# Eight gate panels multiplied two at a time, their matmuls alternating between two PSUM banks

## The chip, the cores and the metric

The kernel runs on one core of a Trainium2 chip. The metric is the device time of one execution in microseconds (us), as the median of several runs. TensorE (PE) multiplies, VectorE (DVE) and ScalarE (ACT) work on elements, GpSimd (POOL) and SyncE (SP) mostly issue DMAs.

## What is computed

One transformer-like block over 512 tokens and 2048 features in float32. The part that the change touches is the gate of the first mixer:

```
h = rms_norm(x) * (1.0 + scale) + shift
u, g = jnp.split(h @ w_in, 2, axis=-1)
pooled = centred_window_mean(u, w) - u          # w = 2, 4, 8, 16 by group of 512 features
y = einsum(pooled, w_grp) * pool_scale
out = (y * jax.nn.silu(g)) @ w_out
```

Behind it come the residual, three gated attention branches and the output projection. Every product is made at more than float32r precision: each operand is split into a high part and a low remainder, and three matmuls (high by high, high by low, low by high) are added in one bank.

## The kernel before

All weights come from one stream in HBM in panels of 128 x 2048 numbers. A panel is used in four **quarters** of 128 x 512. For each quarter ACT rounds the raw numbers to `w_hi` (line 409), DVE takes the remainder `w_lo` (line 419), and PE makes 4 x 3 matmuls of 512 columns (lines 425 to 427, in `tile_products`). `w_hi` and `w_lo` hold four quarters, so the split of quarter s may begin when quarter s - 4 has been used: `split_hi` waits for `w_used`, which the last matmul of each quarter raises. PE waits for `lo_ready` before each quarter. `w_raw` holds the two halves of one panel; SP loads a half (512 KB) as soon as the two quarters that were in it have been split (line 387).

The changed stage, `gate_a`, makes the first eight gate panels (`FRONT` = 8), one per PSUM bank, all eight banks open at once. The weights are stored so that the quarters come in the order needed: the outer loop `j` runs over four groups of four feature tiles of `x1` (this is h), the inner loop `o` over the eight banks, and each (j, o) is one quarter. So the stage has 32 quarters and 384 matmuls. Numbered from the start of the stream, its quarters are 104 to 135; in this text they are numbered 0 to 31 within the stage.

Nothing but program order and semaphores sets the order. ACT and DVE walk through `beats` (i, s), i from 0 to 7 and s from 0 to 3. In beat 4i + s they split quarter 4i + s + 3 and then do a piece of other work. On DVE this is, in this order: `h_low` and `turned` in the first beats (lines 1821 and 1815, which finish h); at **s = 1** `window_sums` and `window_mean` (lines 1785 to 1802), the window mean of one tile of u, with three rounds of additions for i below 4 and four from i = 4 on; at s = 3 `pooled_low` (line 1809). In i = 6 also `gated` (lines 1828 and 1834), at s = 1 and s = 2. The window work of beat (i, 1) thus stands on DVE between the splits of quarters 4i + 4 and 4i + 5.

The stage ahead, `group_a`, uses banks 0 and 1 in turn; ACT empties them (`group_out`, line 1356) and raises `acc_free[0]` and `acc_free[1]`. Behind it stands `group_b`, eight quarters with the same alternation, in which ACT and DVE also finish the gates.

Of the kernel before, what the change touches and what calls it, by code (L numbers as in the profile page):

```python
# [12 lines left out]
P = 128  # L13
# [21 lines left out]
FIRST = {}  # L35
_n = 0
for _name, _count in STAGES:
# [22 lines left out]
FRONT = KT // 2  # L60
# [3 lines left out]
RESULT = {"mem": 0, "front": 8, "pool_u": 10, "group_a": 18, "gate_a": 26, "group_b": 28, "gate_b": 36,  # L64
          "pool_out": 44, "forget": 60, "gates_1": 61, "b": 64, "a": 88, "c": 104, "gated": 112, "branch": 118,
          "out": 118 + 3 * (KT - 1)}
# [87 lines left out]
ONE = 1  # L154


def program(nc, stream, wmod, cvec, xT, memT, cols_in, const_in, dist_in, x_store, c_store, mkv_store, sig_store, silu_store, out):
    ctx = ExitStack()
    with ctx:
        def sem(name):  # L160
            return ctx.enter_context(nc.semaphore(name))
# [11 lines left out]
        def sb(name, shape, dt, at):  # L173
            return nc.alloc_sbuf_tensor_at(name, shape, dt, offset=at)
# [8 lines left out]
        w_hi = sb("w_hi", [P, 4, 4 * P], F32R, at_w + 8 * KB)  # L183
        w_lo = sb("w_lo", [P, 4, 4 * P], F32R, at_w + 16 * KB)
# [4 lines left out]
        x1_hi = sb("x1_hi", [P, KT, T], F32R, at_x1)  # L189
        x1_lo = sb("x1_lo", [P, KT, T], F32R, at_x1 + 32 * KB)  # L190
# [113 lines left out]
        bank = [ctx.enter_context(nc.psum_tensor(f"bank{n}", [P, T], F32)) for n in range(8)]  # L304
# [16 lines left out]
        hi_ready, lo_ready, w_used = sem("w_hi_ready"), sem("w_lo_ready"), sem("w_quarter_used")  # L321
# [12 lines left out]
        acc_free = [sem(f"acc{n}_free") for n in range(2)]  # L334
# [87 lines left out]
        def tile_products(bank_ap, q, k, x_hi, x_lo, kx, start, stop, tokens=T):  # L422

            hi, lo = w_hi[:, q, k * P:(k + 1) * P], w_lo[:, q, k * P:(k + 1) * P]
            nc.tensor.matmul(bank_ap[:, :tokens], hi, x_hi[:, kx, :], start=start, stop=False)  # L425
            nc.tensor.matmul(bank_ap[:, :tokens], hi, x_lo[:, kx, :], start=False, stop=False)  # L426
            return nc.tensor.matmul(bank_ap[:, :tokens], lo, x_hi[:, kx, :], start=False, stop=stop)  # L427
# [621 lines left out]
        def _(pe):  # L1049
# [35 lines left out]
            for j in range(4):  # L1085
                pe.wait_ge(hs_ready, 4 * (j + 1))
                for o in range(FRONT):
# [7 lines left out]
                    for k in range(4):  # L1095
                        mm = tile_products(bank[o], o % 4, k, x1_hi, x1_lo, 4 * j + k, j == 0 and k == 0,
                                           j == 3 and k == 3)
# [15 lines left out]
                group(grp, FIRST["group_a"] + grp, RESULT["group_a"] + 4 * grp)  # L1113
            for j in range(4):
                pe.wait_ge(h_ready, 4 * (j + 1))
                for o in range(FRONT):
                    if j == 0 and o < 2:
                        pe.wait_ge(acc_free[o], RESULT["gate_a"] // 2 + ONE)
                    pe.wait_ge(lo_ready, 4 * FIRST["gate_a"] + FRONT * j + o + 1)
                    for k in range(4):  # L1120
                        mm = tile_products(bank[o], o % 4, k, x1_hi, x1_lo, 4 * j + k, j == 0 and k == 0,
                                           j == 3 and k == 3)
                    mm.then_inc(w_used, 1)
            for grp in range(2, 4):
                group(grp, FIRST["group_b"] + grp - 2, RESULT["group_b"] + 4 * (grp - 2))
            for i in range(KT // 2):
# [1307 lines left out]
```

## Time and profile before

| | |
|---|---|
| median of 3 runs | 2146.92 us (2145.14 to 2147.25) |
| span of the profiled execution, first to last instruction | 2144.3 us |
| PE busy | 2114.5 us, 99% of the span |
| DVE busy | 1638.5 us, 76% |
| ACT busy | 920.1 us, 43% |
| the stage `gate_a` | from 282.99 to 370.03 us of the span |

The profile gives one execution, of which no other time than its span is listed; 2.6 us lie between the span and the median of the runs. In a row of instructions the figure behind the count is the busy time, then the mean in ns of one; idle time of the engine in front of an instruction is in brackets with what ended it.

### The profile page before, as it was taken

What the parts mean: (1) busy time and instruction counts of PE and PEld (TensorE: products, weight loads), DVE (VectorE), ACT (ScalarE), POOL (GpSimd) and SP (SyncE); (2) the same over time, 40 slices, a digit from 0 to 9 for tenths busy, and PEclk for the clock granted to TensorE, in tenths of its full rate; (3) what the DMA queues carried; (4) which work ended last, traced back from release to release, by engine and by line L of the source; (5) the groups of instructions that cost most, each with busy time, mean ns of one, the idle gap of its engine ahead of it and who ended that gap; (6) DMA issues with size and microseconds to landing.
All of it is one profiled execution on the core that took longest, in us unless ns stands there. A gap on an engine that the chain in (4) does not pass through costs nothing.

```text
span 2144.3 us, 35680 instructions
## 1 busy us (share of the span) xinstructions
PE 2114.5 (99%) x12168; PEld 1835.5 (86%) x12168; DVE 1638.5 (76%) x2684; ACT 920.1 (43%) x1581; POOL 76.9 (4%) x145
## 2 busy tenths in 40 slices
PE   7899999999999999999999999999999999999999
PEld 6788888788887999999998888888787888888999
DVE  6887877775667888888886666666868776777887
ACT  6434454433335444444444444444545444223433
POOL 0000000000000000000000000000000000010000
PEclk9999999999999999999999999999999999999999
DMA  9766432565544343343333222222222223665543
GB/s 381 266 243 234 178 96 97 208 219 191 177 144 132 123 144 128 121 142 131 119 105 119 89 88 88 88 90 87 70 81 78 89 89 121 205 213 181 193 142 109
DMA packets 85935, 310.76 MB, mean 145 GB/s; under 512 B 9765, under 2 KB 12213, under 8 KB 77505
## 3 DMA queue, kind: packets, MB, share of 16 engines
q1 hardware_dynamic: 71568, 258.24, 35.6%
q0 software_dynamic: 11520, 46.68, 6.2%
q10 hardware_dynamic: 2738, 4.47, 0.6%
q8 instruction: 59, 0.97, 0.2%
q14 instruction: 50, 0.41, 0.1%
HBM read 284.41 MB, written 24.94 MB: 144 GB/s over the span
## 4 chain that ended last, share of the span: by engine, by line
PE 83%; DVE 6%; ACT 3%; DVEq 3%; DMA 2%; issue 1%; ACTq 0%
PE bank L425 18%; PE bank L427 18%; PE bank L426 18%; PE bank L1172 9%; PE bank L1174 9%; PE bank L1173 9%; DVE w_lo L419 2%; ACT w_hi L409 1%; PE bank L554 1%; PE bank L585 1%; DMA w_raw<-stream 1%; DMA front_raw<-stream 1%; PE bank L567 1%; DVEq L414 1%; ACT probs L637 1%
## 5 line engine op out<-in xcount | busy, mean ns | idle before, releaser
L425 PE MATMUL bank<-x_hi,w_hi 128*128 128x512 f32 x2000 | 789.1, 395 | 3.6 <-ACTq L1357 1.2
L427 PE MATMUL bank<-x_hi,w_lo 128*128 128x512 f32 x2000 | 779.1, 390 | 0.0
L426 PE MATMUL bank<-x_lo,w_hi 128*128 128x512 f32 x2000 | 778.6, 389 | 0.0
L419 DVE TENSOR_TENSOR w_lo<-w_raw,w_hi 128x512 fp32r<-128x512 f32 x468 | 324.2, 693 | 315.6 <-ACT w_hi L409 286.6
L409 ACT ACTIVATE w_hi<-w_raw 128x512 fp32r<-128x512 f32 x468 | 295.9, 632 | 572.4 <-PE bank L427 477.0
L425 PEld LDWEIGHTS bank<-x_hi,w_hi 128*128 128x128 f32 x2000 | 375.4, 188 | 94.4 <-issue 8.9
L1172 PE MATMUL bank<-x_hi,pw_hi 128*128 128x256 f32 x1568 | 444.0, 283 | 0.8 <-issue 0.7
L1173 PE MATMUL bank<-x_lo,pw_hi 128*128 128x256 f32 x1568 | 443.7, 283 | 0.0
L1174 PE MATMUL bank<-x_hi,pw_lo 128*128 128x256 f32 x1568 | 443.7, 283 | 0.0
L427 PEld LDWEIGHTS bank<-x_hi,w_lo 128*128 128x128 f32 x2000 | 375.4, 188 | 79.6
L426 PEld LDWEIGHTS bank<-x_lo,w_hi 128*128 128x128 f32 x2000 | 375.7, 188 | 75.4 <-issue 0.2
L1172 PEld LDWEIGHTS bank<-x_hi,pw_hi 128*128 128x128 f32 x1568 | 301.0, 192 | 1.5 <-issue 1.1
L1173 PEld LDWEIGHTS bank<-x_lo,pw_hi 128*128 128x128 f32 x1568 | 301.0, 192 | 0.0
L1174 PEld LDWEIGHTS bank<-x_hi,pw_lo 128*128 128x128 f32 x1568 | 301.0, 192 | 0.0
L1467 ACT ACTIVATE pw_hi<-w_sum 128x1024 fp32r<-128x1024 f32 x112 | 118.9, 1061 | 188.1 <-PE bank L1174 156.6
L1964 DVE TENSOR_TENSOR pw_lo<-w_sum,pw_hi 128x1024 fp32r<-128x1024 f32 x112 | 137.3, 1225 | 16.1 <-issue 10.6
L1467 ACT ACTIVATE pw_hi<-pw_raw 128x1024 fp32r<-128x1024 f32 x84 | 89.1, 1061 | 137.5 <-PE bank L1174 133.2
L1964 DVE TENSOR_TENSOR pw_lo<-pw_raw,pw_hi 128x1024 fp32r<-128x1024 f32 x84 | 102.9, 1225 | 13.2 <-issue 6.3
L1639 DVE CUSTOM_DVE_ANT_0 wmod<-wmod,c_rows 128x2048 f32<-128x2048 f32 x48 | 109.8, 2287 | 0.0
L637 ACT ACTIVATE probs<-probs,neg_max 128x256 f32<-128x256 f32 (+3 forms) x112 | 57.1, 510 | 41.7 <-DVE neg_max L707 41.7
L1976 DVE TENSOR_TENSOR w_sum<-pw_raw,pw_raw 128x1024 f32<-128x1024 f32 x56 | 68.6, 1226 | 7.8 <-issue 5.3
L409 ACT ACTIVATE w_hi<-front_raw 128x512 fp32r<-128x512 f32 x64 | 40.5, 632 | 66.1 <-PE bank L427 57.3
(214 smaller groups left out, 1840.5 us busy)
## 6 DMA issues: line engine op xcount, KB each, us to landing
w_raw<-stream SPq DMA_DIRECT2D x234, 512.0 KB, 3.7
pw_raw<-stream SPq DMA_DIRECT2D x112, 512.0 KB, 4.6
wmod<-w_mod_rows SPq DMA_DIRECT2D x32, 1024.0 KB, 6.7
front_raw<-stream SPq DMA_DIRECT2D x16, 1024.0 KB, 9.0
wmod<-w_mod_rows POOLq DMA_DIRECT2D x16, 1024.0 KB, 5.2
sig_store<-logits POOLq DMA_DIRECT2D x45, 256.0 KB, 2.5
sig_back<-sig_store SPq DMA_DIRECT2D x8, 768.0 KB, 5.9
gate_sig<-sig_store SPq DMA_DIRECT2D x7, 768.0 KB, 5.8
```

Of the source, the lines that this page charges most:

```text
L409: nc.scalar.activation(w_hi[:, q, :], raw_quarter(s), ACT.Copy).then_inc(hi_ready, 1)
L419: nc.vector.tensor_tensor(w_lo[:, q, :], raw_quarter(s), w_hi[:, q, :].bitcast(F32), ALU.subtract).then_inc(lo_ready, 1)
L425: nc.tensor.matmul(bank_ap[:, :tokens], hi, x_hi[:, kx, :], start=start, stop=False)
L426: nc.tensor.matmul(bank_ap[:, :tokens], hi, x_lo[:, kx, :], start=False, stop=False)
L427: return nc.tensor.matmul(bank_ap[:, :tokens], lo, x_hi[:, kx, :], start=False, stop=stop)
L637: nc.scalar.activation(seg, seg, ACT.Exp, bias=neg_max[:, k:k + 1], scale=-1.0, accum_out=den[:, k:k + 1]).then_inc(exp_done, 1)
L1172: nc.tensor.matmul(to, hi, x_hi[:, 2 * k + odd, tokens], start=k == 0, stop=False)
L1173: nc.tensor.matmul(to, hi, x_lo[:, 2 * k + odd, tokens], start=False, stop=False)
L1174: mm = nc.tensor.matmul(to, lo, x_hi[:, 2 * k + odd, tokens], start=False, stop=k == 7)
L1467: nc.scalar.activation(pw_hi[f.slot][:, :], source[:, :], ACT.Copy).then_inc(pw_hi_ready, 1)
L1639: nc.vector.tensor_tensor_reduce(out=wmod_sb[slot][:, :], in0=wmod_sb[slot][:, :], in1=c_rows[:, :], scale=1.0, scalar=0.0, op0=ALU.mult, ...
L1964: nc.vector.tensor_tensor(pw_lo[f.slot][:, :], source[:, :], pw_hi[f.slot][:, :].bitcast(F32), ALU.subtract).then_inc(pw_lo_ready, 1)
```

## The change

Only PE's program in `gate_a` changes. The banks are taken in pairs (o, o + 1). Within a pair each high-by-high, high-by-low and low-by-high matmul is made for one bank and then for the other. The number and the shapes of the matmuls and weight loads are the same. PE waits for both quarters of a pair before the first matmul of the pair, at the start of the stage also for both `acc_free` semaphores, and the two `w_used` increments of a pair are raised by its last two matmuls.

```diff
-                for o in range(FRONT):
+                for o in range(0, FRONT, 2):
                     if j == 0 and o < 2:
-                        pe.wait_ge(acc_free[o], RESULT["gate_a"] // 2 + ONE)
-                    pe.wait_ge(lo_ready, 4 * FIRST["gate_a"] + FRONT * j + o + 1)
+                        for n in range(2):
+                            pe.wait_ge(acc_free[n], RESULT["gate_a"] // 2 + ONE)
+                    pe.wait_ge(lo_ready, 4 * FIRST["gate_a"] + FRONT * j + o + 2)
                     for k in range(4):
-                        mm = tile_products(bank[o], o % 4, k, x1_hi, x1_lo, 4 * j + k, j == 0 and k == 0,
-                                           j == 3 and k == 3)
-                    mm.then_inc(w_used, 1)
+                        hi, lo = [[w[:, (o + n) % 4, k * P:(k + 1) * P] for n in range(2)] for w in (w_hi, w_lo)]
+                        kx, start, stop = 4 * j + k, j == 0 and k == 0, j == 3 and k == 3
+                        for n in range(2):
+                            nc.tensor.matmul(bank[o + n][:, :], hi[n], x1_hi[:, kx, :], start=start, stop=False)
+                        for n in range(2):
+                            nc.tensor.matmul(bank[o + n][:, :], hi[n], x1_lo[:, kx, :], start=False, stop=False)
+                        for n in range(2):
+                            mm = nc.tensor.matmul(bank[o + n][:, :], lo[n], x1_hi[:, kx, :], start=False, stop=stop)
+                            if k == 3:
+                                mm.then_inc(w_used, 1)
```

**Where `group_a` ends and `gate_a` begins**, on PE (x2 is the operand of `group_a`, x1 that of `gate_a`). Before:

```order
1275 L426 MATMUL bank1<-x2_lo_61,w_hi_50 128x512
1276 L427 MATMUL bank1<-x2_hi_60,w_lo_51 128x512
1277 L425 MATMUL bank0<-x1_hi_58,w_hi_50 128x512 [waits w_lo_ready,acc0_free,h_ready]
1278 L426 MATMUL bank0<-x1_lo_59,w_hi_50 128x512
1279 L427 MATMUL bank0<-x1_hi_58,w_lo_51 128x512
```

And now:

```order
1276 L427 MATMUL bank1<-x2_hi_60,w_lo_51 128x512
1277 L1125 MATMUL bank0<-x1_hi_58,w_hi_50 128x512 [waits acc1_free,w_lo_ready,acc0_free,h_ready]
1278 L1125 MATMUL bank1<-x1_hi_58,w_hi_50 128x512
1279 L1127 MATMUL bank0<-x1_lo_59,w_hi_50 128x512
1280 L1127 MATMUL bank1<-x1_lo_59,w_hi_50 128x512
1281 L1129 MATMUL bank0<-x1_hi_58,w_lo_51 128x512
```

The wait for bank 1 has moved from the thirteenth matmul of the stage to its first, directly behind the matmul that fills bank 1.

**Where one quarter ends and the next begins**, on PE. Before, with a wait after every twelve matmuls:

```order
1287 L426 MATMUL bank0<-x1_lo_59,w_hi_50 128x512
1288 L427 MATMUL bank0<-x1_hi_58,w_lo_51 128x512
1289 L425 MATMUL bank1<-x1_hi_58,w_hi_50 128x512 [waits w_lo_ready,acc1_free]
1290 L426 MATMUL bank1<-x1_lo_59,w_hi_50 128x512
1291 L427 MATMUL bank1<-x1_hi_58,w_lo_51 128x512
```

And now, with one after every twenty-four:

```order
1298 L1127 MATMUL bank1<-x1_lo_59,w_hi_50 128x512
1299 L1129 MATMUL bank0<-x1_hi_58,w_lo_51 128x512
1300 L1129 MATMUL bank1<-x1_hi_58,w_lo_51 128x512
1301 L1125 MATMUL bank2<-x1_hi_58,w_hi_50 128x512 [waits w_lo_ready]
1302 L1125 MATMUL bank3<-x1_hi_58,w_hi_50 128x512
1303 L1127 MATMUL bank2<-x1_lo_59,w_hi_50 128x512
```

Rows 1299 and 1300 now raise `w_used` for both quarters, where before quarter 0 was released twelve matmuls ahead of quarter 1. The programs of the other engines are unchanged.

## Rows read from the trace of the kernel before

**Rows 1.** The page: busy us, share of the span and instructions of each engine.

```profile
PE 2114.5 (99%) x12168; PEld 1835.5 (86%) x12168; DVE 1638.5 (76%) x2684; ACT 920.1 (43%) x1581; POOL 76.9 (4%) x145
```

**Rows 2.** Stretches: length, busy us of each engine (count), granted clock, DMA.

```profile
core 0: us, PE busy (x) PEld busy (x) DVE busy (x) ACT busy (x) POOL busy (x), PEclk, DMA share, GB/s
...
70.00:86.00 16.00, 10.71 (x85) 10.10 (x84) 12.53 (x20) 9.23 (x16) 0.90 (x2) 1.00 0.80 323
...
283.00:370.00 87.00, 87.00 (x385) 72.06 (x384) 66.23 (x110) 38.96 (x61) 0.00 (x0) 1.00 0.29 91
```

**Rows 3.** Timeline of PE: start, us, line; bank 1 until 282.76, then 0.

```profile
282.53 0.39 PE L426 MATMUL bank<-x_lo,w_hi 128*128 128x512 f32 x1
282.76 0.39 PE L427 MATMUL bank<-x_hi,w_lo 128*128 128x512 f32 x1
282.99 0.39 PE L425 MATMUL bank<-x_hi,w_hi 128*128 128x512 f32 x1
283.21 0.39 PE L426 MATMUL bank<-x_lo,w_hi 128*128 128x512 f32 x1
```

**Rows 4.** Timeline of PE: L600 and L601 into bank 7, L425 elsewhere.

```profile
1192.61 0.39 PE L600 MATMUL bank<-square_hi,blocks_r 128*128 128x512 f32 x1
1192.84 0.39 PE L601 MATMUL bank<-square_lo,blocks_r 128*128 128x512 f32 x1
1193.07 0.39 PE L425 MATMUL bank<-x_hi,w_hi 128*128 128x512 f32 x1
```

**Rows 5.** Timeline of ACT where the stage begins.

```profile
283.25 0.63 ACT L409 ACTIVATE w_hi<-w_raw 128x512 fp32r<-128x512 f32 x1 [0.90 <-PE bank L427]
283.78 0.67 ACT L1356 ACTIVATE x<-bank,cols 128x512 f32<-128x512 f32 x1
```

**Rows 6.** Timeline of DVE: splits of quarters 3, 4 and 5.

```profile
283.91 0.69 DVE L419 TENSOR_TENSOR w_lo<-w_raw,w_hi 128x512 fp32r<-128x512 f32 x1 [0.56 <-ACT w_hi L409]
...
287.51 0.69 DVE L419 TENSOR_TENSOR w_lo<-w_raw,w_hi 128x512 fp32r<-128x512 f32 x1
...
293.29 0.69 DVE L419 TENSOR_TENSOR w_lo<-w_raw,w_hi 128x512 fp32r<-128x512 f32 x1 [0.18 <-issue]
```

**Rows 7.** The same: splits of quarters 8 and 9.

```profile
300.58 0.69 DVE L419 TENSOR_TENSOR w_lo<-w_raw,w_hi 128x512 fp32r<-128x512 f32 x1
...
306.36 0.69 DVE L419 TENSOR_TENSOR w_lo<-w_raw,w_hi 128x512 fp32r<-128x512 f32 x1 [0.18 <-issue]
```

**Rows 8.** The same: quarter 16, and 17 and 18 in one row.

```profile
321.92 0.69 DVE L419 TENSOR_TENSOR w_lo<-w_raw,w_hi 128x512 fp32r<-128x512 f32 x1 [3.36 <-ACT w_hi L409]
...
326.25 1.48 DVE L419 TENSOR_TENSOR w_lo<-w_raw,w_hi 128x512 fp32r<-128x512 f32 x2 [0.18 <-issue]
```

**Rows 9.** The same: splits of quarters 24 and 25.

```profile
341.69 0.69 DVE L419 TENSOR_TENSOR w_lo<-w_raw,w_hi 128x512 fp32r<-128x512 f32 x1 [2.23 <-ACT w_hi L409]
...
346.78 0.69 DVE L419 TENSOR_TENSOR w_lo<-w_raw,w_hi 128x512 fp32r<-128x512 f32 x1 [0.18 <-issue]
```

**Rows 10.** The same: splits of quarters 28, 29 and 31.

```profile
351.91 0.69 DVE L419 TENSOR_TENSOR w_lo<-w_raw,w_hi 128x512 fp32r<-128x512 f32 x1 [2.03 <-ACT w_hi L409]
...
358.66 0.69 DVE L419 TENSOR_TENSOR w_lo<-w_raw,w_hi 128x512 fp32r<-128x512 f32 x1
...
363.71 0.69 DVE L419 TENSOR_TENSOR w_lo<-w_raw,w_hi 128x512 fp32r<-128x512 f32 x1
```

**Rows 11.** Timeline of all engines where PE waits for a split.

```profile
678.50 0.69 DVE L419 TENSOR_TENSOR w_lo<-w_raw,w_hi 128x512 fp32r<-128x512 f32 x1
...
679.34 0.47 PE L425 MATMUL bank<-x_hi,w_hi 128*128 128x512 f32 x1
```

**Rows 12.** Waits from 370 to 394 us: who for whom, us, times, longest.

```profile
PEld bank L425 <- ACTq L1357: 3.0, 5, 1.6
```

**Rows 13.** DMA issues from 283 to 370 us: count, KB, us to landing.

```profile
w_raw<-stream SPq DMA_DIRECT2D x15, 512.0 KB, 3.8
```

**Rows 14.** Timeline of PE: four 64-row matmuls in one row, 0.70 us together.

```profile
1181.89 0.70 PE L554 MATMUL bank<-k_t,q_t 64*128 64x256 f32 x4
```

## The prediction

> **What bounds the kernel now.** I read the page first: TensorE is busy for 2114.5 us, 99% of the span, VectorE 76%, ScalarE 43% [rows 1]. The table of stretches says the same of the changed stage alone: PE is busy for all 87.00 us, at a granted clock of 1.00, and DVE for 66.23 us [rows 2]. So the stage lasts as long as its 384 matmuls take to start: 87.04 us / 384 = 226.7 ns, which I call the pitch. A quarter of twelve takes 2.72 us, a pair of quarters 5.44 us. Only two things can move the time: another pitch, or a wait of PE where there is none now. PE waits for `w_lo`, so DVE's timeline has to be read next, from split to split.
>
> **The pitch.** What alternation offers is already in the trace wherever the output bank changes. Into the stage, from bank 1 to bank 0, the starts are 282.53, 282.76, 282.99 and 283.21: 0.23 us across the change and 0.22 to 0.23 on both sides of it [rows 3]. Elsewhere two matmuls go to bank 7 between matmuls of a panel in bank 0 or 1: 0.23 us from L600 to L601 in one bank, 0.23 us from L601 back to L425 in another [rows 4]. A matmul thus does not wait for the one ahead because both add into one bank. I take no gain. The bounds: 512 columns at 2.4 GHz last 213.3 ns, so at most 13.4 ns x 384 = 5.1 us are there; and no row excludes a small loss, since a switch at every single matmul has no row here; 2 ns each would be 0.8 us. The Trainium skill ("TensorE: Matmul & The Clock Gate", Back-to-back issue gap) gives 512 / 2.4 + 2.5 = 216 ns for an isolated matmul; by it up to 10.9 ns x 384 = 4.2 us could be gained, but it ties the rest to no bank, and the rows show 226.7 ns.
>
> **The entry.** The stage's first matmul must now find bank 1 free too. Bank 1 is filled by the matmul of 282.76. ACT splits first (283.25), then empties the bank from 283.78 for 0.67 us, to 284.45 [rows 5]. From the end of what PE waits for to its matmul it takes 0.15 us: split end 678.50 + 0.69 = 679.19, matmul 679.34 [rows 11]; I use this wake everywhere. With 0.04 us for the drain behind the copy PE starts at 284.64 instead of 282.99: **1.65 us**. Before, this was hidden behind the 2.72 us of quarter 0.
>
> **The handover of a pair.** This is the main term. Before, quarter s was released twelve matmuls ahead of quarter s + 1, and each split had three quarters, 8.16 us, until it was needed. Now two are released together (4i and 4i + 1), and both of their successors (4i + 4 and 4i + 5) must be split within the one pair that runs meanwhile, 5.44 us. Let S be the start of that meanwhile pair. The first release is on the matmul 0.45 us before S, and ACT's split starts 283.25 - 282.76 = 0.49 us after a releasing matmul starts: S + 0.04. DVE's split starts 283.91 - 283.25 = 0.66 us later [rows 5, 6]: S + 0.70. Between it and the next split stands the window work of beat s = 1; call the time from split to split X. The second split ends 0.69 us after its start, PE wakes 0.15 us later. So the next pair starts at S + 1.54 + X, against S + 5.44: PE waits **X - 3.90 us**.
>
> X, read from DVE's timeline:
> - i = 0: 287.51 to 293.29, 5.78 us [rows 6]. Wait 1.88.
> - i = 1: 300.58 to 306.36, 5.78 us [rows 7]. Here DVE comes late besides: from the split of quarter 5 (293.29) to that of quarter 9 (306.36) it works without waiting for anybody for 13.07 us, and two pairs of matmuls cover 10.88. Wait 2.19. Before, the same surplus ate the reserve of 8.16 us and cost nothing.
> - i = 2 and 3: 321.92 to 326.25, 4.33 us [rows 8]. Wait 0.43 each.
> - i = 4 and 5: one more round of additions, 341.69 to 346.78, 5.09 us [rows 9]. Wait 1.19 each.
> - i = 6: with `gated(0)`, 351.91 to 358.66, 6.75 us [rows 10]. Wait 2.85.
> - i = 7: its window work stands between quarters 32 and 33, in `group_b`, where quarters are again released one by one. No wait.
>
> The other pairs (4i + 6 and 4i + 7) have little between their splits and fit. The tightest is the last, quarters 30 and 31: from split 29 to split 31 DVE needs 363.71 - 358.66 = 5.05 us [rows 10], so PE could start at S + 7.45 + 5.05 + 0.69 + 0.15 = S + 13.34, and it is due at S + 8.29 + 5.44 = S + 13.73. Hidden by 0.4 us; the range covers that.
>
> **The sum**: 1.65 + 1.88 + 2.19 + 2 x 0.43 + 2 x 1.19 + 2.85 = **11.8 us**.
>
> **What else moves.** The half panel that SP loads lands 3.8 us after its issue [rows 13]. It is issued when the second split of a pair ends, 0.15 us before that pair starts on PE, and first wanted 5.5 us later: covered by 1.8 us, and if that cover went, the excess would be added to a handover. In `group_b` PE already waits, 3.0 us in five waits for ACT to empty banks 0 and 1 [rows 12]. That is a chain of ACT and DVE which begins with the last pair; it moves with the stage and neither gives the loss back nor adds to it, 0 to 0.5 us. POOL's program begins its next loads behind the eighth gate, so it shifts as a whole. The later stages keep their order and their waits, so I take nothing there.
>
> **The rivals.**
>
> *The two matmuls of a pair overlap* (faster). The trace has matmuls that run together: four with 64 rows take 0.70 us in all [rows 14], though those share the array between two heads. If matmuls in different banks overlapped, p being the pitch, the stage would last 1.65 (entry) + 7.32 (handover i = 0 past its meanwhile pair's start) + 13.07 (i = 1) + 2 x 5.87 + 2 x 6.63 + 8.29 us, plus 24p for each of the eight pairs that no handover spans: 55.3 us + 192p. Check: at 226.7 ns that is 98.8 us, 11.8 more than 87.0. It is faster than before only below (87.0 - 55.3) / 192 = 165 ns. At half the pitch it would be 77 us, 10 us faster: 2137. All 128 rows and columns are used by each matmul here, and rows 3 and 4 show no overlap: 2%.
>
> *The pitch falls to the columns' own 213.3 ns*. By the same formula 96.2 us, 9.2 more: 2156.1. The handovers take back most of a faster pitch. 6%, inside the range.
>
> *Nothing to see* (within 0.2%): the waits exist but are won back in `group_b`, all of its 3.0 us, and DVE makes up i = 1. This would leave 11.8 - 3.0 - 0.3 = 8.5 us, 2155.4, still not the same. For no change the handovers as a whole must be absent, which needs ACT and DVE to be released otherwise than the semaphores say: 2%.
>
> *The clock falls.* Eight new waits of up to 2.9 us could lower TensorE's clock. Against it: from 70 to 86 us PE is busy for only 10.71 of 16 us, and the granted clock is 1.00 [rows 2]. If one pair behind each of the three longest waits ran at 1.2 GHz, 3 x 5.44 = 16.3 us would be added: 2175. The Trainium skill ("TensorE: Matmul & The Clock Gate", A second HAM failure mode: psum-queue depth-cycling) reports that going through banks in turn can make PE idle so often that its clock swings; the kernel before goes through eight banks in this stage at 1.00 throughout, so the trace does not bear it out. 4%.
>
> **How the numbers follow.** The span becomes 2144.3 + 11.8 = 2156.1 us. The median lies 2.6 us above the span of the profiled execution, and the change leaves that alone: 2146.9 + 11.8 = **2158.7 us**. Chances: this forecast 86%, the faster pitch 6%, the clock 4%, overlap 2%, no change 2%. The range runs from a stage with some gain in pitch and some recovery (2155.5) to late landings, the last pair and `group_b` each adding their few tenths, with a pitch 2 ns longer (2162). A measurement here can tell about 0.2%, 4.3 us, from no change; all cases but two are slower by more: slower 96%, the same 2%, faster 2%.
>
> **What would show it.** The new lines' matmuls must start 0.23 us apart within a pair; with 0.22 or less the pitch term is wrong. PE must have eight new waits and no others, all at the first matmul of a pair: one of 1.65 us at the entry, released by ACT's drain behind L1356, and seven released by the DVE split of the odd quarter (5, 9, 13, ...), the smallest about 0.4 us, the largest 2.9 us, ahead of quarters 28 and 29. The stage should last 98.8 us, and `group_b` should begin 11.8 us later with its five waits unchanged. Waits at the other pairs (quarters 6, 10, ...), released by ACT or a DMA, would make the prediction too low; the handover formula is wrong if i = 2 and 3 wait for more than i = 4 and 5.

## The result and the profile after

| | before | changed |
|---|---|---|
| median | 2146.92 us (2145.14 to 2147.46, 5 runs) | 2160.97 us (2160.27 to 2163.41, 5 runs) |
| ratio of the runs | 1 | 1.0071, 95% interval 1.0060 to 1.0082 |
| span of the profiled execution | 2144.3 us | 2159.3 us |
| from the last matmul ahead of the stage to the first behind it | 87.27 us | 101.75 us |

The change made the kernel slower by 14.1 us by the medians; by the ratio and its interval it is 15.2 us, 12.9 to 17.6. The forecast was 11.8 us. The median lies within the range given (2155.5 to 2162.0); 2146.92 x 1.0071 = 2162.2 us lies 0.2 us beyond its upper end. The direction and the mechanism of the main term were right; the sum was 2.3 us too small by the medians and 3.4 us by the ratio.

First the page and the stretches of the changed kernel (busy us of each engine, granted clock). They answer to [rows 1, 2]; the stage now lies between 283 and 384 us.

```profile
span 2159.3 us, 35680 instructions
...
PE 2117.8 (98%) x12168; PEld 1835.8 (85%) x12168; DVE 1637.8 (76%) x2684; ACT 919.2 (43%) x1581; POOL 76.9 (4%) x145
```

```profile
core 0: us, PE busy (x) PEld busy (x) DVE busy (x) ACT busy (x) POOL busy (x), PEclk, DMA share, GB/s
286.00:387.00 101.00, 91.77 (x391) 73.69 (x391) 67.00 (x112) 37.38 (x60) 0.00 (x0) 0.98 0.24 78
366.00:371.80 5.80, 3.35 (x15) 2.44 (x13) 4.97 (x10) 1.63 (x4) 0.00 (x0) 0.98 0.00 0
371.80:375.20 3.40, 3.27 (x8) 2.64 (x9) 3.03 (x6) 2.10 (x4) 0.00 (x0) 0.53 0.48 152
```

PE's busy time over the whole kernel has hardly changed, but between 286 and 387 us, behind the wait at the entry, PE now stands still for some nine microseconds in a hundred. The second thing to see is the granted clock: 1.00 in the whole stage before, 0.53 in the 3.4 us from 371.8 on.

Who PE waited for in the stage (us in all, times, longest):

```profile
PE bank L1125 <- DVE w_lo L419: 10.8, 8, 2.6
```

This row counts from the end of the matmul ahead, which the profile puts 0.39 us behind its start, and not from the pitch; by the starts of the matmuls, as they are compared below, the eight waits are 12.1 us. They stand where the prediction put them. The profile charges the one at the entry to a split as well; it ends with ACT's emptying of bank 1, since the run that adds only that condition (below) has the same wait. The edges of the stage, to be laid beside [rows 3]: the last matmul ahead, the first of the stage, and the first behind it.

```profile
282.62 0.39 PE L427 MATMUL bank<-x_hi,w_lo 128*128 128x512 f32 x1
284.60 0.47 PE L1125 MATMUL bank<-x_hi,w_hi 128*128 128x512 f32 x1 [1.59 <-DVE w_lo L419]
...
384.37 0.39 PE L425 MATMUL bank<-x_hi,w_hi 128*128 128x512 f32 x1
```

And the largest handover, at the seventh panel. DVE's timeline, against [rows 10]:

```profile
364.44 0.69 DVE L419 TENSOR_TENSOR w_lo<-w_raw,w_hi 128x512 fp32r<-128x512 f32 x1 [4.20 <-ACT w_hi L409]
365.06 0.70 DVE L1793 TENSOR_TENSOR wsum<-urow 128x527 f32<-128x527 f32 x1
...
371.19 0.69 DVE L419 TENSOR_TENSOR w_lo<-w_raw,w_hi 128x512 fp32r<-128x512 f32 x1
```

PE's timeline behind it (start of the first of two matmuls, end of the second less that start):

```profile
371.93 1.22 PE L1125 MATMUL bank<-x_hi,w_hi 128*128 128x512 f32 x2 [2.58 <-DVE w_lo L419]
372.95 1.05 PE L1127 MATMUL bank<-x_lo,w_hi 128*128 128x512 f32 x2
373.80 1.05 PE L1129 MATMUL bank<-x_hi,w_lo 128*128 128x512 f32 x2
374.66 0.78 PE L1125 MATMUL bank<-x_hi,w_hi 128*128 128x512 f32 x2
375.27 0.62 PE L1127 MATMUL bank<-x_lo,w_hi 128*128 128x512 f32 x2
375.73 0.63 PE L1129 MATMUL bank<-x_hi,w_lo 128*128 128x512 f32 x2
376.20 0.62 PE L1125 MATMUL bank<-x_hi,w_hi 128*128 128x512 f32 x2
```

From split to split are 371.19 - 364.44 = 6.75 us, the very figure of before. DVE stood idle for 4.20 us ahead of the first, until ACT, which had itself waited for PE's release, had made `w_hi`; PE then waits for the second split. Behind the wait a pair of matmuls takes 373.80 - 372.95 = 0.85 us, where a pair takes 375.73 - 375.27 = 0.46 us three rows further down: 427 ns against 227 ns each, which is the engine at 1.2 GHz in place of 2.4. The pitch of 227 ns between alternating matmuls, 0.46 us for two, is that of before [rows 3, 4].

### The profile page after: what moved, and what is told of

The parts are those of the page before. It is cut to its first block, busy times and chain, and to the rows that moved or that the text cites. A ratio compares the mean times of both kernels' runs of the same rounds, so it can differ in the third digit from the quotient of the medians.

```text
span 2159.3 us, 35680 instructions
## 1 busy us (share of the span) xinstructions
PE 2117.8 (98%) x12168; PEld 1835.8 (85%) x12168; DVE 1637.8 (76%) x2684; ACT 919.2 (43%) x1581; POOL 76.9 (4%) x145
## 4 chain that ended last, share of the span: by engine, by line
PE 85%; DVE 6%; ACT 3%; DVEq 3%; issue 1%; DMA 1%; ACTq 0%
PE bank L425 18%; PE bank L427 17%; PE bank L426 17%; PE bank L1180 9%; PE bank L1182 9%; PE bank L1181 9%; DVE w_lo L419 2%; ACT w_hi L409 1%; PE bank L554 1%; PE bank L585 1%; PE bank L567 1%; DVEq L414 1%; PE bank L1125 1%; PE bank L1127 1%; PE bank L1129 1%
## 5 line engine op out<-in xcount | busy, mean ns | idle before, releaser
L425 PE MATMUL bank<-x_hi,w_hi 128*128 128x512 f32 x1872 | 739.2, 395 | 3.6 <-ACTq L1365 1.4
L427 PE MATMUL bank<-x_hi,w_lo 128*128 128x512 f32 x1872 | 729.2, 390 | 0.0
L426 PE MATMUL bank<-x_lo,w_hi 128*128 128x512 f32 x1872 | 728.9, 389 | 0.0
L425 PEld LDWEIGHTS bank<-x_hi,w_hi 128*128 128x128 f32 x1872 | 351.4, 188 | 89.2 <-issue 8.7
L427 PEld LDWEIGHTS bank<-x_hi,w_lo 128*128 128x128 f32 x1872 | 351.4, 188 | 74.6
L426 PEld LDWEIGHTS bank<-x_lo,w_hi 128*128 128x128 f32 x1872 | 351.7, 188 | 70.3 <-issue 0.2
```

## The experiments

**What was to be told apart.** Theory A: alternation itself does nothing to a matmul; the loss is the handover of pairs, and its size is set by what DVE has to do between the two splits of a pair. Theory B: part of the loss is in the alternation, through the pitch, the restart or the clock. Within A there are two edits: the release of both quarters at the pair's end, and the joint wait ahead of a pair.

A **wait** in the numbers below is the distance from one matmul's start to the next, less the pitch of 0.227 us. Before each group of runs the kernel before ran on the same chip; ratios are against it.

**e1 and e12: the pairs without the alternation.** The waits ahead of a pair stay, but twelve matmuls go into one bank and then twelve into the other. In e1 the last matmul raises both releases:

```diff
                     for k in range(4):
-                        hi, lo = ...
-                        ...
+                    for n in range(2):
+                        for k in range(4):
+                            mm = tile_products(bank[o + n], (o + n) % 4, k, ...)
+                    mm.then_inc(w_used, 2)
```

> The changed kernel with its waits and its releases kept (both splits awaited ahead of a pair, both quarters released by the pair's last matmul) but without the alternation: twelve matmuls into one bank, then twelve into the other. Theory A (only the handover of the pairs costs, alternation neither costs nor gains): the same eight waits as in the changed kernel, 12.1 us in all with the long one of 2.7 us ahead of quarter 28, the same fall of the clock behind it, stage end 14.3 us later than before, time 2161 us. Rival B (part of the loss is the alternation itself, through restarts or through the clock): the waits stay but 2 to 5 us of the loss go, 2156 to 2159 us.

Measured: 2164.32 us, ratio 1.0083 (1.0066 to 1.0100). Slower than the kernel that alternates, by 3.4 us in the medians and by 3.2 us from edge to edge of the stage (104.95 against 101.75), which neither theory had: the 2161 us expected were missed. The waits ahead of the seven pairs are 2.02, 2.11, 0.84, 0.65, 1.69, 1.41 and 2.98 us. Six are 0.22 to 0.24 us longer than those of the changed kernel, one matmul's pitch: there the first release comes with the last matmul but one, and here with the last. The one ahead of quarter 8 is no longer (2.11 against 2.14): it follows a pair at the lower clock, and in the longer time of that pair DVE caught up. The other part is the clock, which fell twice, behind the waits of 2.02 and 2.98 us:

```profile
297.40:301.00 3.60, 3.29 (x8) 2.61 (x9) 3.33 (x6) 2.24 (x4) 0.00 (x0) 0.58 0.50 141
```

```profile
297.71 0.58 PE L425 MATMUL bank<-x_hi,w_hi 128*128 128x512 f32 x1 [1.85 <-DVE w_lo L419]
298.09 0.63 PE L426 MATMUL bank<-x_lo,w_hi 128*128 128x512 f32 x1
298.51 0.63 PE L427 MATMUL bank<-x_hi,w_lo 128*128 128x512 f32 x1
```

So e1 differed from the changed kernel in two things, not in one. e12 mends this: the same order, but the two releases on the last two matmuls, as in the changed kernel.

```diff
+                            if n == 1 and k == 3:
+                                mm.then_inc(w_used, 1)      # on the matmul before the last
                             mm = nc.tensor.matmul(bank[o + n][:, :], lo, ...)
-                    mm.then_inc(w_used, 2)
+                    mm.then_inc(w_used, 1)
```

> The changed kernel without the alternation, but with exactly its points of release, on the last two matmuls of a pair (the earlier one raised both on the last, 0.23 us later for one of the splits, and its waits were 0.23 us longer and its clock fell twice). Theory A: the waits of the changed kernel to within 0.05 us (1.75, 1.79, 2.14, 0.6, 0.4, 1.45, 1.2, 2.7), the clock falls behind the longest; stage 101.7 us, 2161 us. If the clock again falls twice, it depends on more than the length of the wait. Rival B: waits or pitch differ.

Measured: 2161.66 us, ratio 1.0070 (1.0055 to 1.0086); the changed kernel's was 1.0071. Waits 1.75, 1.78, 2.12, 0.60, 0.42, 1.46, 1.18 and 2.74 us, against 1.75, 1.79, 2.14, 0.62, 0.42, 1.46, 1.18 and 2.74. The whole loss is there without a single alternation, which is what theory A says. The clock fell behind the waits of 2.12 and 2.74 us; in the profile of the changed kernel only behind the last. For this second fall the stage of the profiled execution takes 103.38 us, 1.6 more than that of the changed kernel; this execution was the slowest of the four (2163.17 us), so the medians do not carry the difference.

**e2: release the first quarter by its own last matmul**, with the joint waits kept and no alternation.

```diff
                     for n in range(2):
                         for k in range(4):
                             mm = tile_products(bank[o + n], (o + n) % 4, k, ...)
-                    mm.then_inc(w_used, 2)
+                        mm.then_inc(w_used, 1)
```

> As the kernel without alternation and with the joint waits, but each quarter is released by its own twelfth matmul, so the first of a pair 2.72 us sooner. Theory A (the late release is what makes the handover long): waits only at the entry (1.7 us), ahead of quarter 8 (1.5 us, where DVE has 13 us of work for 10.9 us of matmuls) and perhaps ahead of quarter 28 (0.3 us); no fall of the clock; with 0.1 us of slow restart for each wait 3.4 to 3.8 us over before, 2150.5 us. Rival (the joint wait for two splits costs it): five or more waits remain and the loss stays over 8 us, above 2155 us.

Measured: 2150.80 us, ratio 1.0018 (1.0008 to 1.0027). Waits 1.75 us at the entry, 1.59 us ahead of quarter 8 and 0.26 us ahead of quarter 28; the clock stays at 1.00. Both as expected. Who PE waited for in this run, from 283 to 400 us:

```profile
PE bank L425 <- DVE w_lo L419: 3.0, 2, 1.6
PE bank L425 <- ACTq L1359: 0.9, 1, 0.9
```

**e3: the other half**, the kernel before with its wait ahead of each quarter, but both releases at the end of the second.

```diff
-                    mm.then_inc(w_used, 1)
+                    if o % 2 == 1:
+                        mm.then_inc(w_used, 2)
```

> The kernel before with its wait ahead of every single quarter, but both quarters of a pair released by the last matmul of the second. Theory A: a split now has only the pair's 5.44 us until the first of the two is needed but 8.16 until the second; the window work stands between the two, so it is mostly hidden: one wait of about 1.5 us ahead of quarter 9, some tenths near quarter 28 to 30, and in the stage behind it up to 2 us more waiting for the banks: 4.2 us over before, 2151 us. Late release and joint wait together cost 11.8, but either alone 3 to 4.5 us. Rival (the late release alone makes the loss): 10 us or more, above 2157 us.

Measured: 2151.67 us, ratio 1.0022 (1.0013 to 1.0032). One wait of 1.50 us ahead of quarter 9, three of 0.20 to 0.26 us at quarters 29, 30 and 33, and in the next stage 2.98 us for bank 0, against 1.38 us in the kernel before, with a fall of the clock behind it (0.81 granted from 377 to 386 us). So either edit alone costs 4 to 5 us, of which e2 has 1.75 us from the entry, and e3 2.9 us from the next stage; both together cost 14. With only one of them there is still a quarter of slack for the second split; with both, the split of the second quarter has 5.44 us and all of DVE's work in front of it.

**e4: the entry alone**, the kernel before with the wait for bank 1 moved to the stage's first matmul.

```diff
-                        pe.wait_ge(acc_free[o], RESULT["gate_a"] // 2 + ONE)
+                        for n in range(2):
+                            pe.wait_ge(acc_free[n], RESULT["gate_a"] // 2 + ONE)
```

> The kernel before, only that the first matmul of the stage waits for bank 1 too. Theory A: one wait of 1.65 to 1.75 us at the stage's start and 0.1 us for the slow restart, nothing else moves: 2148.7 us. Rival (the later reserve of DVE swallows it, or the delay grows): 2147 us or over 2150 us.

Measured: 2148.65 us, ratio 1.0010 (1.0001 to 1.0020). One wait of 1.75 us, and the second matmul behind it 0.08 us late: 1.87 us more from edge to edge of the stage.

**e5 and e11: the window work taken out from between the splits**, in the changed kernel. Nothing is left out; DVE does the same work one beat earlier. e11 is the same kernel again, measured beside e10.

```diff
-                    if s == 1:
+                    if s == 0:
                         window_sums(8 + i)
                         window_mean(8 + i)
```

> The changed kernel, only that DVE does the window work of a panel one beat earlier, behind the split of quarter 4i + 3 and no longer between those of 4i + 4 and 4i + 5. Nothing is left out. Theory A (the loss is the work between the two splits of a pair): the waits ahead of quarters 4, 12, 16, 20, 24 and 28 go; there remain the entry (1.7 us) and the wait ahead of quarter 8 (1.5 us, DVE's surplus of h work), no fall of the clock, and one wait of the next stage shrinks by 0.7 us: 2.3 us of waits plus 0.3 us of restarts over before, 2149.5 us. Rival B (alternation itself costs through the pitch or the clock): the loss stays above 5 us, 2152 us or more.

> The changed kernel with the window work one beat earlier, once more, on the same chip as the kernel without the alternation: ratio to before 1.0011 to 1.0013, stage 90.7 us; both theories as said there.

Measured: 2148.20 us, ratio 1.0011 (1.0001 to 1.0020), and 2149.18 us, ratio 1.0012 (1.0003 to 1.0021). In both only two waits are left, 1.75 us at the entry and 1.50 to 1.51 us ahead of quarter 8. Those ahead of quarters 4, 12, 16, 20, 24 and 28, 8.2 us together, are gone, with their restarts and the fall of the clock. The stage in e5 (granted clock 1.00):

```profile
283.00:374.00 91.00, 88.06 (x388) 72.52 (x388) 67.00 (x111) 37.98 (x61) 0.00 (x0) 1.00 0.27 87
```

From e5's timeline of DVE, the splits of quarters 14 and 15 with `pooled_low` between them and the window work behind both, where it no longer stands ahead of the second half of a pair:

```profile
319.80 0.69 DVE L419 TENSOR_TENSOR w_lo<-w_raw,w_hi 128x512 fp32r<-128x512 f32 x1 [3.20 <-ACT w_hi L409]
320.41 0.68 DVE L1817 TENSOR_TENSOR x_lo<-tmp,x_hi 128x512 fp32r<-128x512 f32 x1
321.18 0.69 DVE L419 TENSOR_TENSOR w_lo<-w_raw,w_hi 128x512 fp32r<-128x512 f32 x1
321.81 0.71 DVE L1793 TENSOR_TENSOR wsum<-urow 128x527 f32<-128x527 f32 x1
```

This is the experiment that shows the cause. From edge to edge the stage takes 90.74 us in e5 and 101.75 in the changed kernel: 11.0 of the 14.5 us lost there depended on where 3.5 to 4.3 us of DVE's work a panel (the window work) stood, in a kernel whose TensorE program was the changed one.

**e10: the same without the alternation**, with the releases as in e12.

> The window work one beat earlier, joint waits ahead of a pair and release by its last two matmuls as in the changed kernel, but twelve matmuls into one bank and twelve into the other. Beside the next kernel it isolates the alternation where no wait is over 2 us and the clock stays at 1.00. Theory A (alternation neither costs nor gains): stage 90.7 us, waits of 1.75 us at the entry and 1.5 us ahead of quarter 8, the same time as the next kernel within 0.03%. Rival B (alternation gains or costs 2 ns or more per matmul): the two stages differ by 0.8 us or more.

Measured: 2148.94 us, ratio 1.0012 (1.0003 to 1.0021), the ratio and interval of e11. From the last matmul ahead of the stage to the first behind it e10 takes 90.75 us, e11 90.73 and e5 90.74. Who PE waited for from 280 to 378 us, a row that reads the same in e10 and e11:

```profile
PE bank L1125 <- DVE w_lo L419: 2.9, 2, 1.6
```

The timeline of PE in e10, into one bank, and behind it that of e11, two banks in turn:

```profile
340.52 0.39 PE L1125 MATMUL bank<-x_hi,w_hi 128*128 128x512 f32 x1
340.75 0.39 PE L1126 MATMUL bank<-x_lo,w_hi 128*128 128x512 f32 x1
340.97 0.39 PE L1129 MATMUL bank<-x_hi,w_lo 128*128 128x512 f32 x1
341.20 0.39 PE L1125 MATMUL bank<-x_hi,w_hi 128*128 128x512 f32 x1
```

```profile
340.13 0.62 PE L1129 MATMUL bank<-x_hi,w_lo 128*128 128x512 f32 x2
340.58 0.62 PE L1125 MATMUL bank<-x_hi,w_hi 128*128 128x512 f32 x2
341.04 0.62 PE L1127 MATMUL bank<-x_lo,w_hi 128*128 128x512 f32 x2
341.49 0.62 PE L1129 MATMUL bank<-x_hi,w_lo 128*128 128x512 f32 x2
```

Three matmuls take 0.68 us in e10, two take 0.45 to 0.46 us in e11. The stages differ by 0.02 us in 384 matmuls, 0.05 ns each: in these traces alternation is worth less than 0.1 ns a matmul, either way.

**e6 and e9: the same move in the kernel before**, as a control; e9 is the same kernel again.

> The control: the same move of the window work in the kernel before, without pairs. Theory A: PE never waited in this stage, so nothing is won in it; the move frees ACT and DVE a little earlier at its end, so that the wait of 1.6 us in the next stage for an emptied bank shrinks by up to 1.5 us: 2145.4 us, between 2145 and 2147. If the move itself is worth more than 3 us, the run before it says less about the pairs.

> The kernel before with the window work one beat earlier, once more and in more rounds. In its first run PE's last matmul came 1.7 us sooner and the ratio was 0.9994 (0.9984 to 1.0004). Theory: the wait of the next stage for an emptied bank is gone (1.3 to 1.7 us): ratio 0.9993, 2145.3 us. Rival (nothing that the median can show): ratio 1.000 within 0.0004.

Measured: 2145.00 us, ratio 0.9994 (0.9984 to 1.0004), and 2144.61 us, ratio 0.9992 (0.9983 to 1.0001). The stage has one new wait of 0.2 us, ahead of quarter 8; the wait for bank 0 in the next stage, 1.38 us, is gone. In both profiles `group_b` ends earlier than before, by 1.3 and 1.2 us. The medians say 1.0 and 1.5 us; the intervals reach just beyond 1, so this small gain is seen in the trace but not proven by the times. Of the 12 to 13 us that the move is worth in the changed kernel it explains little more than one.

**e7: `gated(0)` behind the split of quarter 29** in place of ahead of it, in the changed kernel.

```diff
+                    if i == 6 and s == 2:
+                        gated(0)
                     if i == 6 and s in (2, 3):
                         yg_low(s - 2)
-                    if i == 6 and s in (1, 2):
-                        gated(s - 1)
+                    if i == 6 and s == 2:
+                        gated(1)
```

> The changed kernel, only that DVE's first gate product stands behind the split of quarter 29 and not ahead of it. Theory A: the wait ahead of quarter 28 falls from 2.7 to 1.2 us, but a new one of 1.9 us comes ahead of quarter 30, so the sum of waits rises by 0.2 us. The clock: if it falls only behind a wait as long as 2.7 us, it stays at 1.00 here and 1.4 us come back: 2159.8 us. If it does not depend on that one wait, it falls here too and the time is 2161 us or more.

Measured: 2160.27 us, ratio 1.0067 (1.0050 to 1.0084). The waits are 1.09 us ahead of quarter 28 and 1.90 us ahead of quarter 30, together 0.25 us more than the one of 2.74 us, and the clock stays at 1.00:

```profile
368.00:375.00 7.00, 6.07 (x27) 4.72 (x26) 5.35 (x10) 1.75 (x3) 0.00 (x0) 1.00 0.26 75
```

From edge to edge the stage is 1.0 us shorter than in the changed kernel, although it waits more. With the added waiting (0.25 us) and one restart more (0.1 us) counted in, the fall of the clock had cost 1.3 to 1.4 us in the changed kernel. The two traces say so; the two medians (2160.27 and 2160.97 us), taken beside different runs of before, are no test of it, and e7's profiled execution was the fastest of its four.

**e8: one round of additions more** in each of the panels i = 2 to 5 of the changed kernel (the last round is made twice, with the same values).

```diff
+                    if j == level - 1:
+                        for _ in range(again):          # again = 1 for 2 <= i < 6
+                            nc.vector.tensor_tensor(wsum[j % 2][:, :width], source[:, :width],
+                                                    source[:, 1 << j:(1 << j) + width], ALU.add)
+                            dve.drain()
```

> The changed kernel with the last round of window additions done twice in the panels i = 2 to 5 (0.78 us more of DVE work each, with the same values). Theory A (wait = X - 3.9 us): the waits ahead of quarters 12, 16, 20 and 24 grow by 0.78 us each, to about 1.4, 1.2, 2.2 and 2.0 us; 3.2 us more than the changed kernel, 2164.2 us. Rival (a pitch that alternation slowed would hide part of the work): less than 2 us more.

Measured: 2164.50 us, ratio 1.0084 (1.0067 to 1.0101). The four waits are 1.39, 1.20, 2.23 and 1.95 us, in place of 0.62, 0.42, 1.46 and 1.18: each 0.77 us longer, as the 0.78 us of DVE work say. The clock fell behind the waits of 2.15 and 2.75 us here, once more than in the changed kernel, so the stage of this profile is 4.8 us longer (106.51 against 101.75 us) and not 3.1; it was the slowest of four executions, and the median is 3.5 us higher. That a wait is X less a constant is shown by the four waits.

## Why the prediction was right and wrong

**The pitch**: right. 227 ns alternating or not; e10 and e11 settle it to 0.1 ns a matmul. The 216 ns by the Trainium skill's formula for an isolated matmul ("TensorE: Matmul & The Clock Gate", Back-to-back issue gap) were reached in this stage in no run; the shortest distance between two starts was 224 ns.

**The places and the sizes of the waits**: right. By step, in us:

| ahead of | forecast | measured |
|---|---|---|
| entry | 1.65 | 1.75 |
| quarter 4 | 1.88 | 1.79 |
| quarter 8 | 2.19 | 2.14 |
| quarter 12 | 0.43 | 0.62 |
| quarter 16 | 0.43 | 0.42 |
| quarter 20 | 1.19 | 1.46 |
| quarter 24 | 1.19 | 1.18 |
| quarter 28 | 2.85 | 2.74 |
| sum | 11.8 | 12.1 |

The entry was 1.75 us in every run that has it, 0.1 more than forecast: from the end of ACT's copy (284.31) to the matmul (284.60) are 0.29 us, not 0.19. The wake of 0.15 us had been read where the split alone was awaited; here the wait for the split still stood behind the one for the bank. For quarter 20 I had taken X from quarter 24, [rows 9]; the split-to-split time of its own panel holds an idle time marked as issue, 0.45 us before and 0.44 us now. Ahead of quarter 12 ACT began its split 0.32 us after the meanwhile pair's start in place of 0.03; why is open. No wait stands at the other pairs, as said, the last one included.

**The steps that failed.** Two things that a wait brings with it are not in the sum. First the **restart**: the second matmul behind a wait starts 0.31 to 0.34 us after the first in place of 0.227, 0.08 to 0.11 us at each of the first seven waits, 0.66 us together. The effect was in the trace of before, where a matmul behind a wait takes 0.47 us [rows 11] and every other 0.39 [rows 3], and I read only the wake from it. Second the **clock**: I kept it apart as a rival of 4%, since it had stayed at 1.00 through short waits from 70 to 86 us [rows 2]. It fell, but once and for seven matmuls. Behind the wait ahead of quarter 28 the excess over the pitch adds up to 1.52 us, restart included. With 12.11 + 0.66 + 1.52 = 14.3 us the 14.5 us between the edges of the stage are accounted for but for 0.2 us, and these lie in thirty further matmuls close behind the waits, which start 0.229 to 0.240 us after the one ahead. So 0.3 of the 2.7 us that the stage is over the forecast are in the waits themselves, and 2.4 in what follows them, which the sum had put at nothing.

**The clock's rival** had the right mechanism and the wrong size: 16.3 us, three whole pairs at the lower clock, against some 1.4 to 1.6 us for each fall. A fall is over within seven to nine matmuls. (Even a whole pair would have cost 24 x 0.2 = 4.8 us more, and not 5.44, since a matmul takes 427 ns there and not twice 227.) The range should have taken one or two falls in, 1.4 to 3 us, and would have reached to 2165. Of the Trainium skill's case of a kernel that cycles through banks and whose PE idles so often that its clock swings ("TensorE: Matmul & The Clock Gate", A second HAM failure mode: psum-queue depth-cycling) the runs bear out the idling and not the banks: e12 does not alternate and its clock falls twice, e5 and e11 alternate and their clock stays at 1.00. The waits matter.

How often the clock falls may also be what parts the executions of one kernel. Those of the changed kernel are three of 2160.3 to 2161.0 us at a mean granted clock of 0.999 (the profiled one among them, with one fall) and two of 2163.0 and 2163.4 us at 0.998; e12 has 2163.2 us at 0.998 (profiled, two falls) and three of 2161.3 to 2162.0 at 0.999. The others have no trace, and the kernel before has executions at 0.998 too, so this is not shown.

**From the span to the median.** The 2.6 us that were added for this, with the remark that the change leaves them alone, were wrong, and hid a part of the error. In each run on record an execution takes 1.6 to 1.7 us more than its own span, 2160.97 against 2159.3 us in the changed kernel; so the profiled execution of before took about 2145.9 us (an estimate, 2144.3 + 1.6), and was not the median. From span to span the change costs 15.0 us, 3.2 more than forecast. That the median came out only 2.3 us above the forecast is in part luck.

**`group_b`**: right within what was allowed. Its waits are 3.2 us in five in place of 3.0 [rows 12]:

```profile
PEld bank L425 <- ACTq L1365: 3.2, 5, 1.8
```

**Behind it** the profiled executions differ by another 0.5 us (15.0 in the spans, 14.5 in the stage). I put little of that down to the change, since `group_b` has some 0.15 us of it and the rest is within the scatter: the same PE work that lies between 700 and 1130 us in the kernel before takes 1.1 us more than there in the profile of the changed kernel, 1.5 us more in e11's and 0.2 us more in e5's, which is the same kernel as e11.

**The handover formula** held: with each panel's own X, X - 3.90 us fits six of seven waits within 0.2 us (the seventh, ahead of quarter 8, is the one that was forecast with DVE's surplus on top), and e8 shows its slope. The argument from cover, 8.16 us for a split before and 5.44 us now, was right too, and e2 and e3 add what the prediction had not worked out: neither the late release nor the joint wait would have done this alone.

## What to carry to other kernels

Taking two units of work together halves the number of handovers but also takes a unit away from the look-ahead; in a ring of four buffers that is the difference between three units of cover and two, and the price is read from the timeline of the engine that fills the buffers, as the longest stretch from one fill to the next. Where work has to be grouped, first move what stands between the two fills of a group to a place between two groups, which cost nothing here (e6, e9). And cost a wait of TensorE as its length plus its consequences: about 0.1 us for the restart, and from some two microseconds on the risk of some 1.5 us at the lower clock.

## What the runs showed of the hardware

- Alternating between two PSUM banks at each matmul, or staying in one for twelve: the pitch of a 512-column matmul with its own weight load is 227 ns in both, 13 ns over its 512 columns at 2.4 GHz.
- TensorE's granted clock fell to the lower level behind waits of 2.02, 2.12, 2.15, 2.74, 2.74, 2.75 and 2.98 us (e1, e12, e8, changed, e12, e8, e1) and in e3 behind one of 2.98 us; it did not behind waits of 2.11, 2.14, 2.15 and 2.23 us in e1, the changed kernel, e7 and e8. Behind the waits of 1.95 us and less in these two stages it never fell. So between 2.0 and 2.2 us the length alone does not decide; what else does is open. The lower clock began with the first matmul behind the wait or up to six later, and lasted for seven to nine matmuls, 427 ns each but for the first and last: 1.5 to 1.7 us in all with the restart.
- Where such a wait was split in two, the time of one fall came back less the added waiting: e7 waited 0.25 us more, and its stage was 1.0 us shorter.
- Behind a wait the second matmul starts 0.31 to 0.34 us after the first in place of 0.227, at each wait of this stage in every run where the clock did not fall at once.
